# Linear attention's second pair of heads: its states' increments made inside the first pair's output loop, its states by scans along the chunks

## The diff under test

For the second pair the seven batches of increments (`states_second`) are multiplied in the first pair's output loop, one for each of the tiles 8 to 14, all into banks 6 and 7. ScalarE copies each batch out to a new buffer `R` (`increments_out`, four copies per batch), with the chunk index innermost in the order of the recurrence. The next batch waits for those copies. `keys_back` of the second pair moves from tiles 6 and 8 to tiles 5 and 7, and both directions of its `ke` share one buffer. GpSimd spreads the chunk decays over 32 columns, and VectorE turns the increments into states by six scans of 32 columns by 36 chunks each, in place in `R`, after the first pair's last `masked`. The second pair's output loop reads its states from `R` with a stride of 36 elements. The first pair's states stay as they were.

```diff
-        ke = [kd[1], [P.sb(f"ke{d}", [128, LT]) for d in range(2)]]
+        ke = [kd[1], [P.sb("ke", [128, LT])] * 2]
+        R = P.sb("R", [128, 2, GDV, NCH])
+        er = P.sb("er", [128, 2, NCH + 1])
+        spread = ke[1][0][:, :].rearrange("p (d v c) -> p d v c", d=2, c=NCH)
+        VW = 32
+        scans = [(d, a) for d in range(2) for a in range(0, GDV, VW)]
...
+                def states_second(i):
+                    if i == 0:
+                        pe.wait_ge(m["kt_ev"], KG * 4)
+                    else:
+                        pe.wait_ge(m["u1_ev"], i)
+                    increments(1, i, bank[6:8]).then_inc(m["u1_mm"], 1)
...
                 def outputs(g):
-                    pe.wait_ge(m["s_ok"], NS * hh + max(steps_needed(n), batches[3][-1] + 1))
+                    if hh:
+                        pe.wait_ge(m["r_ok"], len(scans))
+                    else:
+                        pe.wait_ge(m["s_ok"], max(steps_needed(n), batches[3][-1] + 1))
...
-                                                        S[64 * h:64 * h + 64, d, c, :], start=False, stop=(d == 1),
+                                                        R[64 * h:64 * h + 64, d, :, order[d].index(c)] if hh else S[64 * h:64 * h + 64, d, c, :], start=False, stop=(d == 1),
...
                     for n in range(NO):
                         if n + 1 < NO:
                             products(hh * NO + n + 1)
-                        if hh == 0 and n == 6:
+                        if hh == 0 and n == 5:
                             keys_back(1, 0)
-                        elif hh == 0 and n == 8:
+                        elif hh == 0 and n == 7:
                             keys_back(1, 1)
+                        elif hh == 0 and 8 <= n < 8 + len(batches):
+                            states_second(n - 8)
                         outputs(hh * NO + n)
-                        if n < 2:
-                            states(hh, 5 + n)
+                        if hh == 0 and n < 2:
+                            states(5 + n)
...
+                def scan(j):
+                    d, a = scans[j]
+                    dve.wait_ge(m["u1_ev"], len(batches))
+                    dve.wait_ge(m["er_out"], 2)
+                    x = R[:, d, a:a + VW, :].rearrange("p v c -> p (v c)")
+                    nc.vector.tensor_tensor_scan(x, spread[:, d, :, :].rearrange("p v c -> p (v c)"), x, 0.0, ALU.mult, ALU.add).then_inc(m["r_ok"], 1)
...
+                for j in range(len(scans)):
+                    scan(j)
+                for n in range(NO):
+                    masked(NO + n)
...
+                for d in range(2):
+                    nc.gpsimd.tensor_copy(spread[:, d, :, :], er[:, d, None, 0:NCH].to_broadcast([128, VW, NCH])).then_inc(m["er_out"], 1)
...
+                def increments_out(i):
+                    act.wait_ge(m["u1_mm"], i + 1)
+                    s0, ns = batches[i][0], len(batches[i])
+                    for b in range(2):
+                        for x in range(2):
+                            s1 = s0 + x
+                            d = [d for d in range(2) if order[d][s1] % 2 == b][0]
+                            src = bank[6 + b][:, 0:ns * GDV].rearrange("p (s v) -> p v s", v=GDV)[:, :, x:ns:2]
+                            last = act.activation(R[:, d, :, s1 + 1:s0 + ns + 1:2], src, ACT.Copy)
+                    last.then_inc(m["u1_ev"], 1)
...
                     values_out(n)
+                    if 8 <= n < 8 + len(batches):
+                        increments_out(n - 8)
```

More of the change, by code:

```diff
@@ L1407, in gla_phase @@
         batches = [range(s0, min(s0 + UB, NCH - 1)) for s0 in range(0, NCH - 1, UB)]
-        NB = len(batches)
         NS = NCH - 1
+        VW = 32
+        scans = [(d, a) for d in range(2) for a in range(0, GDV, VW)]
         tiles = [n for j in range(NX // 2) for n in (NX // 2 - 1 - j, NX // 2 + j)]
@@ L1416, in gla_phase @@
         names = ("cst_in",
-                 "exp_q", "exp_k", "qd_ok", "kte_ok", "kt_mm", "kt_ev", "u_mm", "s_ok", "a_mm", "a_ok", "o_mm", "o_ok")
+                 "exp_q", "exp_k", "qd_ok", "kte_ok", "kt_mm", "kt_ev", "u_mm", "s_ok", "r0_ok", "u1_mm", "u1_ev", "er_ok", "er_out", "r_ok", "a_mm", "a_ok", "o_mm", "o_ok")
         m = {n: P.sem(n) for n in names}
@@ L1462, in keys_back, with increments @@
                         last.then_inc(m["kt_mm"], 1)
[L1464 to L1476, removed]
+                def increments(hh, i, banks):
                     for s in batches[i]:
@@ L1481, in states @@
                             for h in range(2):
-                                last = nc.tensor.matmul(ups[i][c % 2][64 * h:64 * h + 64, (s - batches[i][0]) * GDV:(s - batches[i][0] + 1) * GDV],
+                                last = nc.tensor.matmul(banks[c % 2][64 * h:64 * h + 64, (s - batches[i][0]) * GDV:(s - batches[i][0] + 1) * GDV],
                                                         kt[d][p0:p0 + 64, c // 2, 64 * h:64 * h + 64],
                                                         v[p0:p0 + 64, c // 2, (2 * hh + h) * GDV:(2 * hh + h + 1) * GDV], start=True, stop=True)
-                    last.then_inc(m["u_mm"], 1)
+                    return last
+                def states(i):
+                    if i == 0:
+                        pe.wait_ge(m["kt_ev"], KG * 2)
+                        pe.wait_ge(v_in, 16)
+                    if i >= 4:
+                        pe.wait_ge(m["s_ok"], batches[0 if i == 4 else i - 1][-1] + 1)
+                    increments(0, i, ups[i]).then_inc(m["u_mm"], 1)
+                def states_second(i):
+                    if i == 0:
+                        pe.wait_ge(m["kt_ev"], KG * 4)
+                    else:
+                        pe.wait_ge(m["u1_ev"], i)
+                    increments(1, i, bank[6:8]).then_inc(m["u1_mm"], 1)
                 def products(g):
                     hh, n = g // NO, tiles[g % NO]
-                    if g % NO < 2:
-                        pe.wait_ge(m["s_ok"], NS * hh + batches[1 + g % NO][-1] + 1)
+                    if g < 2:
+                        pe.wait_ge(m["s_ok"], batches[1 + g][-1] + 1)
                     if g >= 2:
@@ L1527, in _ @@
                 for hh in range(2):
-                    for i in range(5):
-                        states(hh, i)
-                    if hh:
+                    if hh == 0:
+                        for i in range(5):
+                            states(i)
+                    else:
                         pe.wait_ge(m["qd_ok"], 2)
@@ L1552, in keys_to_end @@
                 def keys_to_end(hh, d):
+                    if hh and d:
+                        dve.wait_ge(m["kt_mm"], 3 * KG)
                     nc.vector.tensor_tensor(ke[hh][d][:, :].rearrange("p (c t) -> p c t", t=CH),
@@ L1569, in prepare, with chain @@
                         queries_decayed(n - 4)
-                def chain(hh, i):
-                    dve.wait_ge(m["u_mm"], hh * NB + i + 1)
+                def chain(i):
+                    dve.wait_ge(m["u_mm"], i + 1)
                     for s in batches[i]:
@@ L1576, in chain @@
                             c, nx = order[d][s], order[d][s + 1]
-                            nc.vector.scalar_tensor_tensor(S[:, d, nx, :], S[:, d, c, :], eb[:, hh, d, c:c + 1],
+                            nc.vector.scalar_tensor_tensor(S[:, d, nx, :], S[:, d, c, :], eb[:, 0, d, c:c + 1],
                                                            ups[i][c % 2][:, (s - batches[i][0]) * GDV:(s - batches[i][0] + 1) * GDV],
@@ L1602, in _ @@
                     nc.vector.memset(S[:, d, order[d][0], :], 0.0)
-                dve.drain()
+                    nc.vector.memset(R[:, d, :, 0], 0.0)
+                    nc.vector.memset(er[:, d, 0:1], 0.0)
+                dve.drain().then_inc(m["r0_ok"], 1)
                 dve.wait_ge(m["cst_in"], 32)
[L1605 to L1613, removed]
+                for i in range(4):
+                    chain(i)
+                for n in range(NO):
+                    masked(n)
+                    if n < 3:
+                        chain(4 + n)
+                    elif n < 9:
+                        prepare(n - 3)
+                for j in range(len(scans)):
+                    scan(j)
+                for n in range(NO):
+                    masked(NO + n)
+            @block.gpsimd
+            def _(pool):
+                pool.wait_ge(m["r0_ok"], 1)
+                pool.wait_ge(m["er_ok"], 2)
+                pool.wait_ge(m["kt_mm"], 4 * KG)
+                for d in range(2):
+                    nc.gpsimd.tensor_copy(spread[:, d, :, :], er[:, d, None, 0:NCH].to_broadcast([128, VW, NCH])).then_inc(m["er_out"], 1)
             @block.scalar
@@ L1622, in exp_keys, with ends_in_order @@
                     act.activation(kd[hh][d][:, :], qd[hh][d][:, :], ACT.Exp, scale=-1.0 / 16).then_inc(m["exp_k"], 1)
+                def ends_in_order(d):
+                    act.drain()
```

(18 more changed lines are left out.)

## The program it belongs to

```python
GLA_HEADS = 4
GLA_DK = 48
GLA_DV = 96
GLA_CHUNK = 64

def gla_scan(q, k, v, log_a, s0):
    ...
    def step(state, inp):
        qi, ki, vi, gi = inp
        b = jnp.cumsum(gi, axis=2)
        b_end = b[:, :, -1:, :]
        q_dec = qi * jnp.exp(b)
        k_dec = ki * jnp.exp(-b)
        a = jnp.where(tri, jnp.einsum('bhtk,bhsk->bhts', q_dec, k_dec), 0.0)
        o = jnp.einsum('bhts,bhsv->bhtv', a, vi) + jnp.einsum('bhtk,bhkv->bhtv', q_dec, state)
        k_to_end = ki * jnp.exp(b_end - b)
        state = jnp.exp(b_end[:, :, 0, :])[..., None] * state + jnp.einsum('bhsk,bhsv->bhkv', k_to_end, vi)
        return state, o
    state, o = lax.scan(step, s0.astype(jnp.float32), (chunks(q), chunks(k), chunks(v), chunks(log_a)))
```

## The kernel as it stood

| what | value |
|---|---|
| time, median of 3 runs (lowest to highest) | 4634.67 us (4631.24 to 4639.12) |
| time of the profiled execution | 4632.39 us |
| its span in the trace | 4630.5 us |
| TensorE matmul busy | 4152.1 us (90%) |
| VectorE busy | 2207.5 us (48%) |
| ScalarE busy | 1488.3 us (32%) |
| GpSimd busy | 465.2 us (10%) |

### Its profile

The page is one execution under the profiler, slowest core; times in us unless marked ns, Lnnn a source line. Parts: engine busy times, 40 slices in busy tenths (PEclk is TensorE's granted clock), DMA queues, the critical chain, the costliest instruction groups (busy, mean ns, idle before and its releaser), DMA issues. The chain is left out here.

```text
span 4630.5 us, 67546 instructions
## 1 busy us (share of the span) xinstructions
PE 4152.1 (90%) x25867; PEld 3327.7 (72%) x25867; DVE 2207.5 (48%) x4810; ACT 1488.3 (32%) x3403; POOL 465.2 (10%) x497
## 2 busy tenths in 40 slices
PE   7999999799769799999879967959999989979799
PEld 4777788577558688778857656847777767758687
DVE  5364111277666542112137666754820256657554
ACT  4001343166312220144227522331111366631211
POOL 3021000200000120000020000032410001000100
PEclk9999999899769899999989968979999999989899
DMA  4254222710236432222361124531112123347221
GB/s 183 87 153 133 74 79 100 245 54 14 94 138 216 175 114 71 91 77 78 124 204 53 38 106 172 187 153 63 63 64 82 46 95 118 95 166 260 98 80 62
DMA packets 231093, 521.49 MB, mean 113 GB/s; under 512 B 46939, under 2 KB 101291, under 8 KB 221427
## 3 DMA queue, kind: packets, MB, share of 16 engines
q1 hardware_dynamic: 206868, 435.06, 26.8%
q0 software_dynamic: 23904, 82.11, 5.0%
HBM read 320.66 MB, written 196.43 MB: 112 GB/s over the span
## 5 line engine op out<-in xcount | busy, mean ns | idle before, releaser
L72 PE MATMUL tm_tacc<-tm_tw_hi,hT_hi 128*128 128x384 f32 (+1 forms) x1120 | 415.3, 371 | 20.2 <-DVE tm_tw_lo L896 9.6
L73 PE MATMUL tm_tacc<-tm_tw_lo,hT_hi 128*128 128x384 f32 (+1 forms) x1120 | 410.1, 366 | 0.0
L74 PE MATMUL tm_tacc<-tm_tw_hi,hT_lo 128*128 128x384 f32 (+1 forms) x1120 | 410.0, 366 | 0.0
L72 PE MATMUL tz_tacc<-tz_tw_hi,hT_hi 128*128 128x512 f32 x896 | 359.4, 401 | 24.9 <-DVE tz_tw_lo L896 12.4
L72 PE MATMUL cm_acc<-hT_hi,cm_wb_hi 128*128 128x512 f32 (+1 forms) x912 | 361.6, 397 | 0.0
L73 PE MATMUL tz_tacc<-tz_tw_lo,hT_hi 128*128 128x512 f32 x896 | 355.7, 397 | 0.0
L74 PE MATMUL tz_tacc<-tz_tw_hi,hT_lo 128*128 128x512 f32 x896 | 355.6, 397 | 0.0
L74 PE MATMUL cm_acc<-hT_hi,cm_wb_lo 128*128 128x512 f32 (+1 forms) x912 | 343.2, 376 | 0.0
L73 PE MATMUL cm_acc<-hT_lo,cm_wb_hi 128*128 128x512 f32 (+1 forms) x912 | 342.8, 376 | 0.0
L808 DVE SCALAR_TENSOR_TENSOR tm_ds<-tm_dg,tm_ds 128x512 f32<-128x512 f32 (+1 forms) x40 | 25.6, 639 | 523.4 <-ACT tm_ds L802 523.4
L72 PEld LDWEIGHTS tm_tacc<-tm_tw_hi,hT_hi 128*128 128x128 f32 x1120 | 211.1, 188 | 65.0 <-POOL tm_tw_lo L920 16.4
(11 more groups left out here) (370 smaller groups left out, 8756.5 us busy)
## 6 DMA issues: line engine op xcount, KB each, us to landing
scr_z<-tz_tz SPq DMA_DIRECT2D x112, 256.0 KB, 2.0
scr_zcm<-cm_zo SPq DMA_DIRECT2D x96, 256.0 KB, 2.0
scr_ztm<-tm_tz SPq DMA_DIRECT2D x68, 256.0 KB, 2.0
out_mx<-scr_mix SPq DMA_DIRECT2D x34, 512.0 KB, 3.6
out_gt<-scr_ztm SPq DMA_DIRECT2D x34, 512.0 KB, 4.6
scr_xres<-out_x POOLq DMA_DIRECT2D x34, 512.0 KB, 4.1
scr_z<-out_xn POOLq DMA_DIRECT2D x34, 512.0 KB, 4.6
cm_area<-in_w_ada POOLq DMA_DIRECT2D x64, 256.0 KB, 3.1
```

The lines of the kernel that those rows point to most:

```text
L72: nc.tensor.matmul(out, ah, bh, start=start, stop=False)
L73: nc.tensor.matmul(out, ah, bl, start=False, stop=False)
L74: return nc.tensor.matmul(out, al, bh, start=False, stop=stop)
```

## Measured

Change in run time: +0.33%.

The kernel after the change took 4651.35 us (median; 4647.99 to 4659.76) against 4636.9 us of the kernel before, measured beside it: a ratio of 1.0033 with a 95% interval of 1.0022 to 1.0043, some 10 to 20 us slower. The profiled execution took 4651.08 us with a span of 4649.2 us.

The account below looks back on a forecast made before the run. The prediction took the first pair's output loop as bound by a closed circle of TensorE and ScalarE, 2.59 us a tile. +18 - 9 us a layer, about +9, gave +17 us in two layers: 4651 us, range 4638 to 4667.

Parts of the forecast that it names:

- The term of the loop: First pair's output loop, tiles after 8: copies and next batch's matmuls join the TensorE-ScalarE circle, +17 to +21 us a layer.
- the per-tile part: First pair's output loop: each of six lengthened tiles costs about 3.2 us more at the low clock, 2.5 at the high.
- the first batch: First pair's output loop: the first batch of increments adds about 2 us a layer, besides the six lengthened tiles.
- the copies' size: First pair's output loop: ScalarE's four copies of a batch hold 1,152 columns in all and take some 1.2 us.
- The term of the scans: Ahead of second pair's first tile: six scans of 2.56 us, 15.3 in all, start when first pair's last mask is done.
- A term put at nothing: GpSimd's spreading of the chunk decays lies off the path, so it adds no time.
- The term given back: Second pair's start: its first three periods lose their delay, 7 us back, up to 10 at high clock; 9 a layer summed.
- The sum: Both layers: +18 and -9 us a layer, about +9, so +17 us in the two layers.
- The way to the other side: Both pairs' loops hold the high clock: a layer pays 12 us, gets 11 back, near 4637; faster 0.08, within 0.2% 0.22.

## Looking back

### Why the prediction was right

The change is slower by 0.33% (4651.35 us against 4636.9), as forecast: 4651 us, range 4638 to 4667.

**Main cause.** In the first pair's output loop a tile's outputs wait for ScalarE's copy of the tile before. The change put two more links in series there: ScalarE's copies of a batch of increments, and the next batch's matmuls, which wait for those copies and stand ahead of the tile's outputs on TensorE. The two stretches from tile 7 to tile 14 grew from 36.1 to 64.5 us, while TensorE waited 1.3 to 1.8 us a tile for the copies. With only the order on TensorE changed, the batch behind the outputs of its tile, the same work took 4623.69 us, 0.9979 of the kernel before; with the increments left out of the loop it took 4618.68, only 5 us less. The added work doesn't make the change slower, its place does.

**The term of the loop: right in kind, too high by some 4 us a layer.** The prediction had +17 to +21 us a layer. Between tiles 7 and 14 (counted from 0) the traces have +12.3 in the first layer and +16.1 in the second, and the per-tile part held: at the high clock 4.19 us against 1.75 (forecast 2.5 more), at the low 5.74 against 2.59 (forecast 3.2 more). The mis-sized step is the first batch, put at +2 us: the period from tile 7 to tile 8 fell from 4.20 us to 3.26 and 3.00, because the transposes of the keys moved out of it to the tile before. With the increments left out it was 3.56 and 3.00 us, so the first batch itself shows no cost. A slip in the copies' size stood behind the 3.2 us too: a batch has 5 steps x 2 directions x 96 = 960 columns, not 1,152. The four copies still took 1.30 to 1.63 us instead of the 1.2 put down, 1.4 to 1.7 ns a column against 0.98 in the plain copies. They are shorter, and they write to a spread target; how much each of the two costs was not tried apart.

**What moved to the tile before.** The way to tile 7 grew by 3.3 us in both layers together, and it did so with the increments left out as well (3.4 us). The transposes show there: the period from tile 6 to tile 7 grew from 1.75 and 2.04 us to 5.42 and 5.07, while others ahead of it became shorter. So up to tile 14 the change costs 31.7 us, 15.8 a layer, and of the 4 us by which the term was too high some 1.6 only lie on the other side of the cut.

**The term of the scans: right in size, wrong in its start in the second layer.** From the slope of the kernel's other scans (256 more columns, 533 ns more) a scan of 1,152 columns was put at 2.56 us. It took 2.53, six of them 14.8 us, where VectorE had waited 2.93 us and worked 13.04 on the recurrence before. So the recurrence as scans saved next to nothing ahead of the first tile, 0.9 us a layer. That the scans start when the first pair's last mask is done held in the first layer only. In the second they started 5.76 us later, because the last batch's copies, which stand at the end of the same serial link, were not done until then.

**A term put at nothing.** GpSimd's spreading of the decays was said to lie off the path. GpSimd's copies slowed the mask of tile 8, and TensorE waited for that mask 1.03 us in the first layer and 0.76 in the second.

**The term given back: close.** Put at 9 us a layer, it was 10.5: 0.9 at the start, 7.2 in the second pair's first three periods, which no longer share VectorE with the recurrence (29.0 to 14.7 us in both layers), and 2.4 in its other tiles.

**The sum.** +18 and -9 us a layer make +18 us for two; +17 was written. Measured were +14.5 us in the medians and +10.8 us in the two stages of the traces; the 3.7 us between these two lie within the interval of the ratio (10 to 20 us). The term of the loop was too high and the term given back too low, and both errors go the same way, so by the stages alone the forecast was some 6 us too high. That the medians came within 3 us of it is in part luck.

**The way to the other side** (the high clock holds in the lengthened tiles and in the second pair's loop, so that a layer pays 12 us and gets 11 back) came half true. The second pair's loop did run at 2.09 us a tile, in 27 of its 32 periods. The first pair's did not stay high: five of the twelve lengthened tiles took over 5 us, mostly at the low clock. The kernel with the batch behind the outputs took 25.6 us less in these twelve tiles; by an estimate from tiles of equal clock some 16 us of that are the serial link and some 9 us the low clock.

### What to carry to other kernels

Before filling idle engine time in a loop with other work, find the loop's closed circle and ask whether the new work, or a wait of it, stands ahead of a member of that circle in an engine's order; behind it, the same work may cost far less. Ask also what waits for the last piece of the work. A recurrence as one long scan isn't faster by itself: price it by the slope of a scan in the trace, and count what it sets free elsewhere. Where TensorE's granted clock changes within a loop, compare tiles of equal clock before a difference is put down to the edit.

### What the runs showed of the hardware

**Strided moving operand.** Matmuls of a 64x96 moving operand with elements 36 floats apart took 0.90 us for sixteen records at the high clock, 0.56 with neighbouring elements; at the low clock they took 0.95 and 0.92. The Trainium skill's page "SBUF — State Buffer", section "Door 1: The DMA port swizzle (why `[64,N]` ≈ `[32,N]`)", says that SBUF is read in lines of 16 bytes and that crossing to a new line has a price, so that fp32 can be strided by four at most for free. The trace agrees at the high clock, with 0.34 us; at the low clock the price is 0.03 us.

**Copies into a spread target.** ScalarE copies a batch out with two instructions of 288 columns and two of 192. Each of the latter writes pairs of elements that lie two floats apart in `R`. They took 0.51 to 0.56 us in batches 0, 1, 4 and 5 and 0.33 to 0.39 in batches 2, 3 and 6 (counted from 0), at either clock of TensorE, in both layers and in all three kernels that have them. In the slow batches a pair lies on both sides of a multiple of four floats (16 bytes) from the start of `R`, in the fast ones it doesn't. The four copies of a slow batch took 1.63 us together in the kernel after, those of a fast one 1.29 to 1.31, and a lengthened tile at the high clock 4.19 us or 3.85. No experiment moved the target, so the placement as the cause is not shown.

**GpSimd beside VectorE.** GpSimd's two copies of 1,152 columns met a mask's additions of two SBUF operands, which took 1.84 us for the pair instead of 0.59 and ended at 1257.18, just behind GpSimd's second copy (1257.04); the predicated copies just ahead of them, which read PSUM, kept their 0.50 us. TensorE waited 1.03 us for that mask. In the timeline of the kernel after:

```profile
1251.54 0.59 DVE L1617 TENSOR_TENSOR gla_asum<-gla_at 64x128 f32<-64x128 f32 x2
...
1254.42 2.62 POOL L1651 COPY gla_ke<-gla_er 128x1152 f32<-128x1152 f32 x2 [344.68 <-PE gla_bank L1464]
...
1254.77 0.50 DVE L1612 COPY_PREDICATED gla_at<-gla_mask,gla_bank 128x128 f32<-128x128 int32 x2
...
1255.34 1.84 DVE L1617 TENSOR_TENSOR gla_asum<-gla_at 64x128 f32<-64x128 f32 x2
...
1257.23 0.69 PE L1523 MATMUL gla_bank<-gla_v,gla_asum 128*128 128x96 f32 x4 [1.03 <-DVE gla_asum L1617]
```

The Trainium skill's page "GPSIMD Engine Reference", section "1. Specifications", says that GpSimd shares its SBUF interfaces with VectorE and that they collide where a VectorE instruction has two SBUF inputs; the trace agrees, with 1.25 us more in one such pair.

**The granted clock.** Small edits moved loops from one level to the other. The second pair's loop ran at 2.09 us a tile, high clock, with strided reads, and at the low clock for nine periods in the first layer with neighbouring ones (second layer: mostly at the high one); the first pair's loop stood at 0.54 of the full clock without the increments (first layer) and at 0.91 and 0.98 with them behind the outputs (first and second layer). What decides it, these runs don't settle.
